# The RWKV-7 recurrence: chunks of 64 tokens as 64x64 products, both directions in one pass

## What was changed

The window of the recurrence becomes 64 tokens: 10 windows in place of 5. All products of the scan become 64x64 (`quad`), placed in the quarters of the array by half window and head. The two 32x32 inverses of a window are joined to one full 64x64 inverse (`below`, `inverse`), so that the solution is one product (`solved`) and the rounds of `pairs` go. Both directions of a pair run in one pass, with the state steps of one direction on VectorE and of the other on ScalarE: eight per direction in place of four. The masked write becomes a multiplication, with both heads and two windows in one instruction. The norm takes its root on one value per token and head (128x10) and spreads the reciprocal by products, in place of a reciprocal of 128x640. GpSimd inverts the blocks of pair 0 too, from the point where five pairs are prepared, and writes the inverse also transposed; the other three batches follow. What is kept through HBM, the loads and the preparation follow the new layout.

The diff, cut to its core. On GpSimd and TensorE (the removed lines are those of `windows` above):

```diff
+SW = 64
+SN = T // SW
+SL = LAT // SW
...
+            pool.wait_ge(prep_ready, 10)
+            invert(0)
+            pool.wait_ge(x_inv_stored, 32)
+            for d in range(2):
+                pool.memset(tt[d][:, :, :], 0.0)
+                pool.memset(gp[d][:, :, :], 0.0)
+            pool.drain()
+            for d in range(2):
+                for p in range(2):
+                    last = slice(SW * p + 32, SW * p + SW)
+                    op = pool.tensor_copy(gp[d][last, :, 32:SW], ident[last, last].unsqueeze(1).to_broadcast([32, SN, 32]))
+                    if d and p:
+                        op.then_inc(presets_made, 1)
+                    pool.drain()
             for i in range(1, 4):
                 invert(i)
...
+                def quad(out, lhs, rhs, row, col, start=True, stop=True):
+                    return pe.matmul(out, lhs, rhs, start=start, stop=stop, tile_position=(SW * row, SW * col),
+                                     skip_group_check=True)
+                def slots():
+                    return [(p, j) for j in range(5) for p in range(2) if 2 * j + p < SN - 1]
+                def window(d, p, j):
+                    if (p, j) in ((0, 4), (1, 3)):
+                        return (0 if d else SL) + p
+                    return (2 if d else 0) + 2 * j + p
+                def triangles(d, g):
+                    n, base = 3 * d + g, 2 * ((3 * d + g) % 2)
+                    if n == 0:
+                        settled(b3_landed[0], 48 * (m + 1))
+                    if n == 3:
+                        settled(b3_landed[1], 48 * (m + 1))
+                    if n >= 2:
+                        settled(tri_ready, 6 * m + n - 1)
+                    for w in range(2 * g, min(2 * g + 2, NW)):
+                        for c in range(2):
+                            for p in range(2):
+                                s = slice(w * P + SW * p, w * P + SW * p + SW)
+                                for h in range(2):
+                                    out = banks[SIDE[p], base + h, 256 * (w % 2) + P * c:256 * (w % 2) + P * c + P]
+                                    mm = quad(out.rearrange("p (c n) -> p c n", c=2), bk[d][SIDE[h], 1 - c, s],
+                                              ar[d][SIDE[h], :, s], h, p)
+                    mm.then_inc(tri_done, 1)
+                def tokens(d, *windows):
+                    for w in windows:
+                        n, c = NW * d + w, slice(w * P, (w + 1) * P)
+                        if n == 0:
+                            pe.wait_ge(v_landed, 16 * (m + 1))
+                            if norm:
+                                pe.wait_ge(y_read, m)
+                        if n == NW:
+                            pe.wait_ge(vrev_ready, m + 1)
+                        if n >= 2:
+                            pe.wait_ge(tok_ready, SN * m + n - 1)
+                        for j, src in enumerate((ar[d][:, 0, c], bk[d][:, 0, c], bk[d][:, 1, c], (vd, vr)[d][:, c])):
+                            mm = pe.transpose(st[:, n % 2, j * P:(j + 1) * P], src, ident[:, :])
+                        mm.then_inc(tok_done, 1)
+                def below(d):
+                    settled(xc_landed[d], 64 * (m + 1))
+                    settled(tri_ready, 6 * m + 3 * d + 3)
+                    settled(tok_ready, SN * m + SN - 1 + d)
+                    for w in range(NW):
+                        for h in range(2):
+                            n = 2 * w + h
+                            for p in range(2):
+                                quad(banks[SIDE[p], 4 + d, 32 * n:32 * n + 32], at_[d][SIDE[p], w, h, 2, :],
+                                     xd[d][SIDE[p], n, :], p, p)
                     for h in range(2):
+                        for p in range(2):
+                            mm = quad(banks[SIDE[p], 4 + d, 320 + SW * h:320 + SW * h + SW], at_[d][SIDE[p], 4, h, 0, :],
+                                      tr[d][SIDE[p], 4, h, 4, :], p, p)
+                    mm.then_inc(solve_done, 1)
+                def keyed(d):
+                    settled(tri_ready, 6 * m + 5)
+                    for w in range(4):
+                        for h in range(2):
+                            n = 2 * w + h
+                            for p in range(2):
+                                mm = quad(banks[SIDE[p], d, SW * n:SW * n + SW], at_[d][SIDE[p], w, h, 0, :],
+                                          tr[d][SIDE[p], w, h, 4, :], p, p)
+                    mm.then_inc(solve_done, 1)
+                def inverse(d):
+                    settled(tri_ready, 6 * m + 6)
+                    settled(solve_read, 8 * m + 2 * d + 1)
+                    for n in range(SN):
+                        for p in range(2):
+                            mm = quad(banks[SIDE[p], 2 + d, 32 * n:32 * n + 32], gp[d][SIDE[p], n, :],
+                                      xt_[d][SIDE[p], n, :], p, p)
+                    mm.then_inc(solve_done, 1)
+                def solved(d):
+                    settled(solve_read, 8 * m + 5 + d)
                     for w in range(NW):
+                        bank = (d, d, 4 + d, 4 + d, 2 + d)[w]
                         for h in range(2):
+                            at = 256 * (w % 2) + P * h
+                            for p in range(2):
+                                mm = quad(banks[SIDE[p], bank, at:at + P].rearrange("p (c n) -> p c n", c=2),
+                                          tt[d][SIDE[p], 2 * w + h, :], tr[d][SIDE[p], w, h, 0:2, :], p, p)
+                        if w in (1, 3, 4):
+                            mm.then_inc(solve_done, 1)
+                def passes(d):
+                    settled(solve_read, 8 * m + 7 + d)
+                    settled(z_dve, 2 * m + d + 1)
+                    if d == 0 and norm:
+                        settled(gn_scaled, 3 * m)
+                    for p, j in slots():
+                        if (p, j) == (0, 4):
+                            continue
+                        w, p_ = divmod(window(d, p, j), 2)
+                        for h in range(2):
+                            mm = quad(banks[SIDE[h], (6, 4)[d] + p, SW * j:SW * j + SW], tr[d][SIDE[p], w, h, 1, :],
+                                      tr[d][SIDE[p], w, h, 2, :], p, h)
+                    mm.then_inc(pass_done, 1)
+                def inputs(d):
+                    for p, j in slots():
+                        w = window(d, p, j) // 2
+                        for c, (lhs, rhs) in enumerate(((3, 4), (2, 0))):
+                            for h in range(2):
+                                mm = quad(banks[SIDE[h], d + 2 * p, SW * j:SW * j + SW], tr[d][SIDE[p], w, h, lhs, :],
+                                          tr[d][SIDE[p], w, h, rhs, :], p, h, start=(j + c == 0), stop=False)
+                    mm.then_inc(pass_done, 1)
+                def natural(d, w, p):
+                    return (4 - w, 1 - p) if d else (w, p)
+                def values(d):
+                    for w in range(NW):
+                        for c, (lhs, kind) in enumerate(((4, 1), (0, 3))):
+                            for p in range(2):
+                                to, b = natural(d, w, p)
+                                for h in range(2):
+                                    quad(banks[SIDE[h], 4 + b, SW * to:SW * to + SW], tr[d][SIDE[p], w, h, lhs, :],
+                                         at_[d][SIDE[p], w, h, kind, :], p, h, start=(d + w + c == 0), stop=False)
+                def queries(d):
+                    for w in range(NW):
+                        for p in range(2):
+                            to, b = natural(d, w, p)
+                            for h in range(2):
+                                mm = quad(banks[SIDE[h], 6 + b, SW * to:SW * to + SW], tr[d][SIDE[p], w, h, 1, :],
+                                          at_[d][SIDE[p], w, h, 3, :], p, h)
+                    mm.then_inc(pass_done, 1)
+                def moved(d, i, p, j):
                     for h in range(2):
+                        mm = quad(banks[SIDE[h], d + 2 * p, SW * j:SW * j + SW], mt[d][SIDE[h], p, j, :],
+                                  sb_[d][SIDE[h], i, :], h, h, start=False)
+                    mm.then_inc(s_done[d], 1)
+                def first_step(d):
+                    settled(mt_ready, 2 * m + d + 1)
+                    settled(s_ready[d], (SL + 1) * m + 2)
+                    moved(d, SL, 1, 3)
+                    moved(d, 0, 0, 0)
+                def step(d, i):
+                    settled(s_ready[d], (SL + 1) * m + 2 + i)
+                    moved(d, i, i % 2, i // 2)
+                def seen(d, i):
+                    w2 = (1 if d else SL + 1) if i == SL else (2 if d else 0) + i
+                    to, b = natural(d, w2 // 2, w2 % 2)
                     for h in range(2):
+                        mm = quad(banks[SIDE[h], 4 + b, SW * to:SW * to + SW], sb_[d][SIDE[h], i, :],
```

(173 more changed lines are left out.)

616 lines of the change are left out of this document (217 added, 399 removed).

## What the kernel has to compute

```python
def wkv7_scan(s0, r, w, k, v, kk, a, reverse):
    def step(s, inp):
        rt, wt, kt, vt, kkt, at = inp
        sa = jnp.einsum('bhvk,bhk->bhv', s, -kkt)
        s = s * wt[:, :, None, :] + sa[..., None] * (kkt * at)[:, :, None, :] + vt[..., None] * kt[:, :, None, :]
        return s, jnp.einsum('bhvk,bhk->bhv', s, rt)
    xs = tuple(jnp.moveaxis(t, 1, 0) for t in (r, w, k, v, kk, a))
    s_fin, ys = lax.scan(step, s0, xs, reverse=reverse)
    return s_fin, jnp.moveaxis(ys, 0, 1)
...
    for dirn in range(2):
...
        s_fin, yd = wkv7_scan(s_init[:, dirn].astype(jnp.float32), r, decay, k_eff, v, kk, a, dirn == 1)
...
    y = outs[0] + outs[1]
    mean = jnp.mean(y, axis=-1, keepdims=True)
    var = jnp.mean(jnp.square(y - mean), axis=-1, keepdims=True)
    y = ((y - mean) * lax.rsqrt(var + GN_EPS)).reshape(b, n, d) * ln_g + ln_b
```

## Baseline

| | before |
|---|---|
| time, median of 3 (all three), us | 3735.76 (3729.38, 3735.76, 3736.93) |
| span of the profiled execution, us | 3736.1 |
| TensorE matmul busy | 3474.7 us, 93% |
| VectorE busy | 2017.0 us, 54% |
| ScalarE busy | 1337.4 us, 36% |
| GpSimd busy | 1392.3 us, 37% |
| instructions of TensorE | 25106 matmuls, 25106 weight loads |

### Profiler output for the unedited kernel

One profiled execution on the slowest core, in us unless ns is written; L12 is line 12 of the kernel. 1 busy time (PEld: TensorE's weight loads), 2 busy tenths in 40 slices (PEclk: granted clock), 3 DMA queues, 4 the chain that ended last, 5 costly groups with the idle time before them and its releaser, 6 DMA issues.

```text
span 3736.1 us, 67641 instructions
## 1 busy us (share of the span) xinstructions
PE 3474.7 (93%) x25106; PEld 3209.7 (86%) x25106; DVE 2017.0 (54%) x3516; ACT 1337.4 (36%) x2306; POOL 1392.3 (37%) x708
## 2 busy tenths in 40 slices
PE   6899999999999998985789999999999899999998
PEld 3789999998899987974688888889998776889997
DVE  7643774564346458569666766435644554431113
ACT  3343224414422245367233332442224323442223
POOL 0454334545643345310671000564335400564334
PEclk9999999999999998986899999999999999999999
DMA  7544554433445443356312111445444300343223
GB/s 270 158 124 147 191 197 141 126 90 113 132 162 185 146 130 114 127 187 219 107 57 61 59 54 30 123 133 176 165 157 123 100 23 1 112 131 90 73 75 119
DMA packets 174289, 460.37 MB, mean 123 GB/s; under 512 B 56892, under 2 KB 66556, under 8 KB 173116
## 3 DMA queue, kind: packets, MB, share of 16 engines
q1 hardware_dynamic: 145596, 438.46, 37.2%
q10 hardware_dynamic: 28512, 19.45, 1.6%
HBM read 419.41 MB, written 38.44 MB: 123 GB/s over the span
## 4 chain that ended last, share of the span: by engine, by line
issue 69%; POOL 16%; PE 6%; POOLq 5%; ACT 1%; DMA 1%; DVE 1%; ACTq 0%; DVEq 0%; SPq 0%
POOL ws L728 16%; POOLq L765 2%; POOLq L760 2%; PE banks L808 2%; PE banks L829 1%; PE banks L813 1%; PE banks L1138 1%; PE banks L839 0%; POOLq L736 0%; PE banks L1108 0%; PE banks L1161 0%; DMA inv_d<-inv_x 0%; DMA wr<-in_w_slabs 0%; DMA l<-in_l 0%; ACT L2043 0%
## 5 line engine op out<-in xcount | busy, mean ns | idle before, releaser
L728 POOL TENSOR_TENSOR ws<-wr,ws 128x1024 fp32r<-128x1024 f32 x509 | 1240.0, 2437 | 2130.8 <-ACT ws L1571 2130.5
L1571 ACT ACTIVATE ws<-wr 128x1024 fp32r<-128x1024 f32 x509 | 538.5, 1058 | 1054.9 <-PE banks L813 441.2
L808 PE MATMUL banks<-hs,ws 128*128 128x320 f32 x3712 | 564.3, 309 | 0.3 <-DVE hs L2703 0.3
L808 PEld LDWEIGHTS banks<-hs,ws 128*128 128x128 f32 x3712 | 549.3, 188 | 1.2 <-DVE hs L2703 0.8
L829 PE MATMUL banks<-hs,ws 128*128 128x320 f32 (+2 forms) x2624 | 443.1, 319 | 46.3 <-DVE hs L2341 14.0
L829 PEld LDWEIGHTS banks<-hs,ws 128*128 128x128 f32 x2624 | 401.1, 192 | 74.6 <-issue 22.3
L829 PE MATMUL banks<-fs,ws 128*128 128x320 f32 x2304 | 373.8, 312 | 13.5 <-DVE fs L3109 7.6
L2482 DVE SCALAR_TENSOR_TENSOR mjunk<-mr,banks 128x1024 f32<-128x1024 f32 x284 | 335.6, 1219 | 73.7 <-DMA mr<-in_m_slabs 50.0
L829 PEld LDWEIGHTS banks<-fs,ws 128*128 128x128 f32 x2304 | 344.2, 188 | 31.3 <-issue 12.2
L808 PE MATMUL banks<-fs,ws 128*128 128x320 f32 x2304 | 351.1, 310 | 0.0
L808 PEld LDWEIGHTS banks<-fs,ws 128*128 128x128 f32 x2304 | 341.7, 188 | 2.3 <-issue 2.3
(11 more groups left out here) (328 smaller groups left out, 4530.9 us busy)
## 6 DMA issues: line engine op xcount, KB each, us to landing
wr<-in_w_slabs SPq DMA_DIRECT2D x509, 512.0 KB, 3.6
mr<-in_m_slabs SPq DMA_DIRECT2D x167, 512.0 KB, 5.2
ar_d<-ar SPq DMA_DIRECT2D x16, 640.0 KB, 3.6
bk_d<-bt SPq DMA_DIRECT2D x16, 640.0 KB, 5.1
ar<-ar_d SPq DMA_DIRECT2D x16, 640.0 KB, 4.2
bk<-bk_d SPq DMA_DIRECT2D x16, 640.0 KB, 5.6
mx<-in_m_slabs SPq DMA_DIRECT2D x16, 512.0 KB, 6.5
rkv<-rkv_d SPq DMA_DIRECT2D x24, 320.0 KB, 4.8
```

The lines of the kernel that those rows point to most:

```text
L728: pool.tensor_tensor(ws[s % 2][:, 1, :], wr[:, s % 2, :], ws[s % 2][:, 0, :].bitcast(F32), ALU.subtract).then_inc(lo_ready, 1)
L808: pe.matmul(pu[:, t % 2, h, 0:HT], ws[s % 2][:, 0, k * P:(k + 1) * P], src[:, k, part, h * HT:(h + 1) * HT], start=(k + part == 0), stop=F ...
L1571: act.activation(ws[s % 2][:, 0, :], wr[:, s % 2, :], ACT.Copy).then_inc(hi_ready, 1)
```

## On the chip

Change in run time: -2.4%.

The kernel after takes 3647.45 us (median of 4 runs, 3640.23 to 3651.53) against 3735.83 us of before (also 4 runs): the ratio is 0.9764, with a 95% interval of 0.9747 to 0.978. The change saves about 88 us. Matmuls of TensorE rose from 25106 to 29474, while its busy time fell from 3474.7 to 3319.8 us.

A forecast was written before the change was run, and what follows sets the result against it. The prediction took TensorE to bound the scan. It summed 96 us from eight shorter pairs plus 28 us from pair 0's inversion, less 10 us for pair 1's inverses, to 114 us saved: 3622 us, between 3565 and 3715.

The forecast's parts named there:

- The bound: Scan: TensorE bounds it, busy 99.04 of 100 us at full clock from 2100 to 2200 us.
- A pass costs 25 to 33 ns, 27 to 35 us per pair: Scan on TensorE: estimate for a 64x64 pass; 532 products, 1064 passes per pair take 27 to 35 us.
- The step that a pass costs the same at any width: TensorE products: a full-size pass costs about 0.12 us whatever its width, since it pays for loading weights.
- The reason given, that products alternate halves of the array: Preparation's 64x32 products alternate array halves at 12.5 ns per pass; basis for 25 to 33 ns per 64x64 pass.
- A pair takes about 52 us: Scan: a pair falls from about 64 to about 52 us, 12 us less, 96 us over eight pairs.
- The 8 to 12 us for hand-offs between engines: Scan, per pair: hand-offs in the solve and the eight state steps add 8 to 12 us.
- The inversion of pair 0 leaves the path, 28 us: Scan's start: TensorE's 27.7 us wait goes, as idle GpSimd inverts beside the preparation; counted as 28 us saved.
- About 10 us back for the inverses of pair 1: Scan: with pair 0 shorter, pair 1's inverses are likelier to be waited for; about 10 us lost.
- The way to end slower: Scan: 64x64 passes do not overlap across array halves, or the clock falls; near 3845 us; chance of slower 0.13.
- 80 us per pair without overlap of the halves: Scan, slower case: at 55 ns a pass a pair takes about 80 us, and the time ends near 3845 us.
- 96 less 10: Scan: 96 us saved over eight pairs, less about 10 us of waiting for pair 1's inverses.

## Afterwards

### Why the prediction was right in its range, and off in its sum

The main cause of the 88 us is the solve of the triangular system on TensorE, which takes about half as long as before. Issuing all its products a second time cost 187 us in the kernel before and 84 us in the kernel after: a difference of about 103 us over the eight pairs, or 14.9 us per pair in the undisturbed part. The traces of the two kernels without doubling agree. With each moment counted once, the solve covers 27.1 us of a pair before and 13.5 us after. There are not fewer passes (240 per pair before, 320 after); they are cheaper: on average 113 ns each at full size and 42 ns in quarters (34 ns with 64 columns in two alternating quarters, 56 to 72 ns with 128 columns). The triangles gave 3.9 us more (10.6 to 6.7) and the products behind the solve 2.7 us (16.5 to 13.8), while the norm took 2.1 us more. Against these gains TensorE's idle time rose from 0.5 to 10.1 us per pair. What was left is 9.3 us per pair, from 64.1 to 54.8 us.

Point by point:

- **The bound.** That TensorE bounds the scan was right: doubled products of the solve lengthened both kernels.
- **A pass costs 25 to 33 ns, 27 to 35 us per pair.** Right in size, near the upper end: the quarter-size passes cover 34.1 us of a pair, 32 ns each. The step that a pass costs the same at any width did not hold for them. With 64 columns they cost 19 ns where four quarters take turns and 34 ns where two do; with 128 columns, which 240 of the 1064 have, 31 ns or more and 56 to 72 ns. The reason given, that products alternate halves of the array, is a part only: with the row halves in blocks instead of in turns, the same passes cost 27 to 58 ns and the kernel took 3692.2 us, about 40 us more, but a pair still took 59.7 us against 64.1 before.
- **A pair takes about 52 us.** It took 54.8 us. The 8 to 12 us for hand-offs between engines came out in size, 10.1 us, but by luck: from 1926.1 to 2200.2 us TensorE waited only about 2.3 us per pair for other engines, and 7.3 us per pair for nothing that the trace shows, 4.1 to 4.6 us of it at each jump back to the loop's start, with the granted clock near its lower level behind it (0.54 of full speed for 5.6 us, after TensorE had been busy 1.07 of 5.4 us). With the loop written out, 5.1 us were left at the six places of the jump in place of 26.4, about 10 us more stood inside the pairs, a pair took 49.5 us, and the kernel 22 us less in all. The Trainium skill (Runtime: NRT & Kernel Launch, section Instruction fetch mechanics) says that a taken branch to outside the stretch of instructions at hand breaks the sequential prefetch and stalls the engine until they are fetched. By that rule, the trace agrees with 4.25 us of standing at a jump of the new loop; the loop before, which jumped as often with about half the passes in it, has no such stop among TensorE's waits from 1700 to 2330 us. That it is the fetching, and not the loop's counter arithmetic, is not shown.
- **The inversion of pair 0 leaves the path, 28 us.** The gap in front of the scan did go, 27.8 us, though 7.7 us of waiting for these inverses came back inside the scan. What the step missed is that work beside the preparation is not free: VectorE's operations there grew from 820 to about 1050 ns, and the preparation from 125.3 to 139.2 us, 13.9 us back. When GpSimd started only behind the preparation, they took 820 ns again, the inversion took 44.4 us in place of 69.4 us, and the kernel lost only about 9 us. The operations that slowed have both inputs in SBUF; the two that read PSUM stayed at 872 and 773 ns (875 and 783 before). The Trainium skill (SBUF — State Buffer, section Who interferes with whom) says that a VectorE instruction with two SBUF inputs contends with a GpSimd instruction that reads SBUF. By that rule, the trace agrees, for both engines.
- **About 10 us back for the inverses of pair 1.** This term was mis-sized by more than half: TensorE waited 34.1 us there, where the kernel before had lost 9.7 us to a batch later in its scan, so 24.4 us more in place of 10. GpSimd's batch of three pairs ended 32 us behind pair 0, and store and load came after it. With the batches behind pair 0 cut to one of their 31 steps, so that they are done early but do not give the inverses, the wait was 0.8 us and the kernel took 3615.29 us, about 38 us less.
- **The way to end slower.** The clock did fall, to 0.90 on average in the scan, but behind stops: with the loop written out it was 0.97 from 1900 to 2100 us, with the same small products. And the price, 80 us per pair without overlap of the halves, was not met: without turns between row halves a pair took 59.7 us (turns between column halves remained).

The sum, by the spans: forecast were 86 us less in the scan (96 less 10) and 28 us less in front of it. Measured were 63.4 us less in the scan, 27.8 us less in front of it, 13.9 us more in the preparation and 9.1 us less elsewhere, which no run explains. The forecast's misses are larger than their sum: about 22 us on the pairs (9.3 in place of 12 us each), about 14 us on the wait for a batch, and the 13.9 us of the preparation, put at nothing. They were in part made up by luck, by those 9.1 us and by the last pair, which took 43.0 us in place of 54.8.

### What to carry to other kernels

When a chain of small matrix products bounds TensorE, cutting them to quarters of the array and letting the quarters take turns can make more products take less time; count what a pass costs in each form, and order the loops so that neighbours use different quarters. Then look at what the old length hid: work beside the chain that was just in time (here GpSimd's batches, whose first one has to be short) and the stops at each jump of a loop. Work moved beside another stage is to be priced on both engines, since both may slow down.

### What the runs showed that was not expected

- TensorE stood for 47.3 us of a scan of 467 us with nothing that the trace shows to wait for, 4.1 to 4.6 us of it at each of six jumps. With every product of the solve doubled in the loop, each of these stops took 7.7 to 8.3 us, so a jump has no fixed price.
- Slower passes hid part of their own price: in the order without turns between row halves these stops fell from 47.3 to 27.8 us, and nearly all that was left stood at the jumps.
- VectorE and GpSimd slowed each other, VectorE's operations with two SBUF inputs by a factor of 1.28 (1051 to 820 ns), GpSimd's whole inversion by 1.56 (69.4 to 44.4 us).
- A 64x64 pass in two alternating quarters cost 34 ns with 32 columns as with 64 (10.8 and 11.0 us for 320 passes each), but 56 to 72 ns with 128.
